# Expert choice in two parts of four tiles, and each layer's first gathered rows in two halves

### What does this kernel compute?

```python
def hier_moe(h, w_group, b_group, w_sub, b_sub, w1, w3, w2):
    p_group = softmax(xf @ w_group + b_group)
    g_w, g_idx = top_k(p_group, 1)
    sub_logits = einsum('td,gde->tge', xf, w_sub) + b_sub
    chosen = sub_logits of group g_idx
    s_w, s_idx = top_k(softmax(chosen), 2)
    gate = g_w * s_w / sum(s_w)
    expert = g_idx * 8 + s_idx
    # each row goes through its two experts, weighted by gate:
    #   (silu(x @ w1[e]) * (x @ w3[e])) @ w2[e]
```

### Which lines change?

The logits of tiles 0 to 3 go to one PSUM bank and those of tiles 4 to 7 to another. VectorE chooses for the first four tiles in three pieces, placed between its other work on the last tiles and in place of the low split of weight piece 0; that split moves behind the tables, beside piece 1's. `route_dve` chooses for the last four. The ranks are made in two banks, those that need only the first part ahead of the second part's mask; the multiplications by the ranks are four instead of two. Each layer's first gathered rows signal after four of eight chunks are turned; both splits are made in halves, and the first four chunks' products wait for the first half alone. VectorE does these ahead of weight piece 2's low split, not behind it. Not shown below: semaphore counts, ScalarE's `route_act` waiting for a mask per four tiles, and the expert tables in the other columns of a bank.

```diff
-ROUTE_MM = TILES // 2 + 4
+EARLY = TILES // 2
+EARLY_FOLDED = 3
+ALL_FOLDED = 6
+ROUTE_MM = 9
...
+    bank, first = (m.ps[0], 0) if 2 * p < EARLY else (m.ps[1], EARLY)
     for k in range(2):
-        t = 2 * p + k
-        last = pe.matmul(m.ps[1][:, t * RP:(t + 1) * RP], m.logit_t[0:LOGITS, k * P:(k + 1) * P],
+        t = 2 * p + k - first
+        last = pe.matmul(bank[:, t * RP:(t + 1) * RP], m.logit_t[0:LOGITS, k * P:(k + 1) * P],
                          m.fold[layer][0:LOGITS, :], start=True, stop=True)
-    if p == TILES // 2 - 1:
+    if 2 * p + 2 in (EARLY, TILES):
...
+    if t == 6:
+        leave_fold(pe, m, s, layer, 0)
     if t >= 4 and t % 2 == 0:
         leave_logits(pe, m, s, layer, (t - 4) // 2)
-    if t >= 5 and t % 2 == 1:
-        leave_fold(pe, m, s, layer, (t - 5) // 2)
     if t == TILES - 1:
+        leave_fold(pe, m, s, layer, 1)
...
+        choice_groups(dve, m, s, layer, 0, step)
...
     leave_scale(dve, m, s, layer, TILES - 1, step)
     leave_lo(dve, m, s, layer, TILES - 2)
+    choice_inside(dve, m, s, 0, step)
     leave_lo(dve, m, s, layer, TILES - 1)
-    split_lo(dve, m, s.w, 0, MOE_AT[layer])
+    choice_experts(dve, m, s, 0, step)
...
+    side, base = m.ps[0], m.ps[1]
+    ranks = choice_ranks(m)
+    n = EARLY * EXPERTS
+
+    def later(t, part, a, b, start, stop):
+        return pe.matmul(ranks[part][:, a * EXPERTS:b * EXPERTS].rearrange("p (u e) -> p u e", e=EXPERTS), m.ones[:],
+                         m.emask[:, t:t + 1, :].to_broadcast([P, b - a, EXPERTS]), start=start, stop=stop)
+
     flat = m.emask[:].rearrange("p t e -> p (t e)")
-    last = pe.matmul(base[:, 0:T_AT], m.before[:], flat, start=True, stop=False)
-    for t in range(TILES - 1):
-        after = TILES - 1 - t
-        last = pe.matmul(base[:, (t + 1) * EXPERTS:T_AT].rearrange("p (u e) -> p u e", e=EXPERTS), m.ones[:],
-                         m.emask[:, t:t + 1, :].to_broadcast([P, after, EXPERTS]), start=False, stop=(t == TILES - 2))
+    pe.wait_ge(s.masked, layer * 4 + 1)
+    pe.matmul(ranks[0], m.before[:], flat[:, 0:n], start=True, stop=False)
+    for t in range(EARLY - 1):
+        later(t, 0, t + 1, EARLY, False, t == EARLY - 2)
+    for t in range(EARLY):
+        later(t, 1, 0, TILES - EARLY, t == 0, False)
+    pe.wait_ge(s.masked, layer * 4 + 2)
+    pe.matmul(ranks[1], m.before[:], flat[:, n:], start=False, stop=False)
+    for t in range(EARLY, TILES - 1):
+        last = later(t, 1, t + 1 - EARLY, TILES - EARLY, False, t == TILES - 2)
     last.then_inc(s.r_mm, 1)
...
+def choice_part(m, part):
+
+    bank, first, n = (m.ps[0], 0, EARLY) if part == 0 else (m.ps[1], EARLY, TILES - EARLY)
+    return slice(first, first + n), n, bank[:, 0:n * RP].rearrange("p (t r) -> p t r", r=RP)
+
+
+def choice_ranks(m):
+
+    return m.ps[0][:, 0:EARLY * EXPERTS], m.tr[1][:, 0:(TILES - EARLY) * EXPERTS]
+
+
+def choice_groups(dve, m, s, layer, part, step):
+
+    ts, n, logit = choice_part(m, part)
+    dve.wait_ge(s.r_mm, layer * ROUTE_MM + (EARLY_FOLDED, ALL_FOLDED)[part])
     group = logit[:, :, 0:NG]
-    step(dve.tensor_reduce(m.gmax[:], group, AX_X, ALU.max))
-    gmax = tiles(m.gmax[:].unsqueeze(2), TILES, NG)
-    step(dve.tensor_tensor(m.gtop[:], group, gmax, ALU.is_equal))
-    step(dve.scalar_tensor_tensor(m.gtop[:], tiles(m.count[:, 0:NG].unsqueeze(1), TILES, NG), -float(NG), m.gtop[:],
-                                  ALU.add, ALU.mult))
-    step(dve.tensor_reduce(m.gfirst[:], m.gtop[:], AX_X, ALU.min))
-    step(dve.tensor_tensor(m.gout[:], m.gtop[:], tiles(m.gfirst[:].unsqueeze(2), TILES, NG), ALU.is_gt))
-    step(dve.scalar_tensor_tensor(m.inside[:].rearrange("p t (g e) -> p t g e", g=NG), tiles(m.gout[:].unsqueeze(3), TILES, NG, NE),
-                                  -3.0e38, logit[:, :, NG:].rearrange("p t (g e) -> p t g e", g=NG), ALU.mult, ALU.add))
-    for t in range(TILES):
+    gmax = tiles(m.gmax[:, ts].unsqueeze(2), n, NG)
+    step(dve.tensor_reduce(m.gmax[:, ts], group, AX_X, ALU.max))
+    step(dve.tensor_tensor(m.gtop[:, ts, :], group, gmax, ALU.is_equal))
+    step(dve.scalar_tensor_tensor(m.gtop[:, ts, :], tiles(m.count[:, 0:NG].unsqueeze(1), n, NG), -float(NG),
+                                  m.gtop[:, ts, :], ALU.add, ALU.mult))
+
+
+def choice_inside(dve, m, s, part, step):
+
+    ts, n, logit = choice_part(m, part)
+    step(dve.tensor_reduce(m.gfirst[:, ts], m.gtop[:, ts, :], AX_X, ALU.min))
+    step(dve.tensor_tensor(m.gout[:, ts, :], m.gtop[:, ts, :], tiles(m.gfirst[:, ts].unsqueeze(2), n, NG), ALU.is_gt))
+    step(dve.scalar_tensor_tensor(m.inside[:, ts, :].rearrange("p t (g e) -> p t g e", g=NG),
+                                  tiles(m.gout[:, ts, :].unsqueeze(3), n, NG, NE), -3.0e38,
+                                  logit[:, :, NG:].rearrange("p t (g e) -> p t g e", g=NG), ALU.mult, ALU.add))
+    for t in range(ts.start, ts.stop):
         last = dve.max(m.cmax[:, t, :], m.inside[:, t, :])
     step(last)
-    for t in range(TILES):
+
+
+def choice_experts(dve, m, s, part, step):
+
+    ts, n, logit = choice_part(m, part)
+    for t in range(ts.start, ts.stop):
         last = dve.max_index(m.cidx[:, t, :], m.cmax[:, t, :], m.inside[:, t, :])
     step(last)
-    step(dve.tensor_copy(m.eid[:], m.cidx[:, :, 0:TOP].rearrange("p t k -> p k t")))
-    dve.tensor_tensor(m.gexp[:], group, gmax, ALU.subtract).then_inc(s.r_act, 1)
-    eid = m.eid[:].rearrange("p k t -> p (k t)")
-    step(dve.tensor_tensor(m.eoh[:], tiles(m.count[:, 0:EXPERTS].unsqueeze(1), n, EXPERTS),
-                           tiles(eid.unsqueeze(2), n, EXPERTS), ALU.is_equal))
-    dve.tensor_tensor(m.emask[:], m.eoh[:, 0:TILES, :], m.eoh[:, TILES:, :], ALU.add).then_inc(s.masked, 1)
-    dve.tensor_scalar(m.cv[:, :, 1, :], m.eoh[:], m.row[:, 0:1], None, ALU.mult)
-    dve.wait_ge(s.r_mm, layer * ROUTE_MM + 6)
-    rank = base[:, 0:T_AT]
-    for k in range(TOP):
-        last = dve.tensor_tensor(m.pick[:, k * TILES:(k + 1) * TILES, :], m.eoh[:, k * TILES:(k + 1) * TILES, :],
-                                 rank.rearrange("p (t e) -> p t e", t=TILES), ALU.mult)
+    step(dve.tensor_copy(m.eid[:, :, ts], m.cidx[:, ts, 0:TOP].rearrange("p t k -> p k t")))
+    last = dve.tensor_tensor(m.gexp[:, ts, :], logit[:, :, 0:NG], tiles(m.gmax[:, ts].unsqueeze(2), n, NG), ALU.subtract)
+    if part == 1:
+        last.then_inc(s.r_act, 1)
+    eoh = m.eoh[:].rearrange("p (k t) e -> p k t e", k=TOP)[:, :, ts, :]
+    step(dve.tensor_tensor(eoh, tiles(m.count[:, 0:EXPERTS].unsqueeze(1).unsqueeze(1), TOP, n, EXPERTS),
+                           tiles(m.eid[:, :, ts].unsqueeze(3), TOP, n, EXPERTS), ALU.is_equal))
+    dve.tensor_tensor(m.emask[:, ts, :], eoh[:, 0], eoh[:, 1], ALU.add).then_inc(s.masked, 1)
+    cv = m.cv[:].rearrange("p (k t) v e -> p k t v e", k=TOP)[:, :, ts, 1, :]
+    dve.tensor_scalar(cv, eoh, m.row[:, 0:1], None, ALU.mult)
+
+
+def route_dve(dve, m, s, layer, step):
+
+    base = m.ps[1]
+    choice_groups(dve, m, s, layer, 1, step)
+    choice_inside(dve, m, s, 1, step)
+    choice_experts(dve, m, s, 1, step)
+    dve.wait_ge(s.r_mm, layer * ROUTE_MM + 7)
+    ranks = choice_ranks(m)
+    for part in range(2):
+        ts = choice_part(m, part)[0]
+        for k in range(TOP):
+            a = slice(k * TILES + ts.start, k * TILES + ts.stop)
+            last = dve.tensor_tensor(m.pick[:, a, :], m.eoh[:, a, :], ranks[part].rearrange("p (t e) -> p t e", e=EXPERTS), ALU.mult)
...
-    split_lo(dve, m, s.w, 1, MOE_AT[layer] + 1)
+    for k in range(2):
+        split_lo(dve, m, s.w, k, MOE_AT[layer] + k)
...
+def turn_first(pe, m, s, layer):
+
+    q, at = s.e, layer * EXPERTS
+    slot = at % q.ring
+    pe.wait_ge(q.xg_full[slot], uses(0, 2, at, q.ring) * 16)
+    pe.wait_ge(q.xt_lo, at + 1)
+    rows = m.xg[:, slot, :].rearrange("p (n c) -> p c n", c=DC)
+    for c in range(DC):
+        last = pe.transpose(m.tr[0][:, c * P:(c + 1) * P], rows[:, c, :], m.ident[:])
+        if c == DC // 2 - 1:
+            last.then_inc(s.part_tr, 1)
+    last.then_inc(q.xt_tr, 1)
+
+
+def first_part(m, part):
+
+    return slice(part * DC // 2, (part + 1) * DC // 2), m.tr[0][:, part * BANK:(part + 1) * BANK].rearrange("p (c n) -> p c n", c=DC // 2)
+
+
+def first_hi(act, m, s, layer):
+
+    q, at = s.e, layer * EXPERTS
+    for part, ready, done in ((0, (s.part_tr, PARTS_TURNED_AT + layer + 1), s.part_hi), (1, (q.xt_tr, at + 1 + q.ring), q.xt_hi)):
+        chunks, turned = first_part(m, part)
+        act.wait_ge(*ready)
+        act.activation(m.xt_hi[:, at % q.ring, chunks], turned, ACT.Copy).then_inc(done, 1)
+
+
+def first_lo(dve, m, s, layer):
+
+    q, at = s.e, layer * EXPERTS
+    for part, ready, done in ((0, (s.part_hi, PARTS_SPLIT_AT + layer + 1), s.part_lo), (1, (q.xt_hi, at + 1), q.xt_lo)):
+        chunks, turned = first_part(m, part)
+        dve.wait_ge(*ready)
```

(79 more changed lines are left out.)

### What does the profiler show before the change?

One profiled execution on the slowest core, in us unless ns is written; L12 is line 12 of the kernel. 1 busy time (PEld: TensorE's weight loads), 2 busy tenths in 40 slices (PEclk: granted clock), 3 DMA queues, 4 the chain that ended last, 5 costly groups with the idle time before them and its releaser, 6 DMA issues.

```text
span 2401.0 us, 32790 instructions
## 1 busy us (share of the span) xinstructions
PE 2265.2 (94%) x11976; PEld 1891.7 (79%) x11976; DVE 1615.0 (67%) x1415; ACT 1271.9 (53%) x1273; POOL 484.4 (20%) x391
## 2 busy tenths in 40 slices
PE   7999999969999999996999999999979999999992
PEld 5878888858888778885999888888857888888781
DVE  5342332578888888886522645665678888888886
ACT  6422231457777777774421211211457777777773
POOL 1200000012322333220000211222013233343220
PEclk9999999989999999998999999999989999999996
DMA  3411201059999999997623321221179999999995
GB/s 121 161 46 36 64 17 49 36 203 361 374 372 371 369 362 376 379 374 244 183 85 105 95 75 57 79 74 40 71 270 376 374 377 371 376 373 361 368 356 218
DMA packets 136191, 540.08 MB, mean 225 GB/s; under 512 B 29648, under 2 KB 62416, under 8 KB 85440
## 3 DMA queue, kind: packets, MB, share of 16 engines
q1 hardware_dynamic: 107760, 470.61, 53.4%
q0 software_dynamic: 28368, 68.61, 8.1%
HBM read 516.06 MB, written 56.62 MB: 239 GB/s over the span
## 4 chain that ended last, share of the span: by engine, by line
PE 61%; DMA 17%; DVE 11%; ACT 6%; issue 5%; SPq 0%; DVEq 0%; ACTq 0%; POOL 0%; POOLq 0%
DMA raw<-in_moe_w_dram 14%; PE ps_pj L471 13%; PE ps_pj L473 13%; PE ps_pj L472 13%; PE ps_tr L471 5%; PE ps_tr L473 5%; PE ps_tr L472 5%; DVE w_lo L445 5%; ACT w_hi L439 5%; PE ps_tr L1797 1%; PE ps_aux L1421 1%; PE ps_tr L1138 1%; DVE x_sb L2115 1%; PE ps_aux L1131 1%; DVE xt_lo L1844 1%
## 5 line engine op out<-in xcount | busy, mean ns | idle before, releaser
L445 DVE TENSOR_TENSOR w_lo<-raw,w_hi 128x2048 fp32r<-128x2048 f32 x424 | 972.6, 2297 | 275.4 <-ACT w_hi L439 271.0
L439 ACT ACTIVATE w_hi<-raw 128x2048 fp32r<-128x2048 f32 x424 | 812.9, 1918 | 355.1 <-DMA raw<-in_moe_w_dram 174.6
L471 PE MATMUL ps_pj<-w_hi,xt_hi 128*128 128x512 f32 x1024 | 412.2, 403 | 5.0 <-DVE xt_lo L1844 4.7
L473 PE MATMUL ps_pj<-w_hi,xt_lo 128*128 128x512 f32 x1024 | 406.1, 397 | 0.0
L472 PE MATMUL ps_pj<-w_lo,xt_hi 128*128 128x512 f32 x1024 | 405.5, 396 | 0.0
L471 PE MATMUL ps_pj<-w_hi,ht_hi 128*128 128x256 f32 x1024 | 294.7, 288 | 1.3 <-ACT v_out L1446 1.3
L472 PE MATMUL ps_pj<-w_lo,ht_hi 128*128 128x256 f32 x1024 | 288.8, 282 | 0.0
L473 PE MATMUL ps_pj<-w_hi,ht_lo 128*128 128x256 f32 x1024 | 288.6, 282 | 0.0
L471 PEld LDWEIGHTS ps_pj<-w_hi,xt_hi 128*128 128x128 f32 x1024 | 194.2, 190 | 50.1 <-DVE xt_lo L1844 5.5
L473 PEld LDWEIGHTS ps_pj<-w_hi,xt_lo 128*128 128x128 f32 x1024 | 193.4, 189 | 46.9
L472 PEld LDWEIGHTS ps_pj<-w_lo,xt_hi 128*128 128x128 f32 x1024 | 193.6, 189 | 43.7
(11 more groups left out here) (270 smaller groups left out, 3217.4 us busy)
## 6 DMA issues: line engine op xcount, KB each, us to landing
raw<-in_moe_w_dram SPq DMA_DIRECT2D x384, 1024.0 KB
raw<-in_sgu_w_in_dram SPq DMA_DIRECT2D x16, 1024.0 KB
raw<-in_gla_w_in_dram SPq DMA_DIRECT2D x8, 1024.0 KB
h_rows<-raw POOLq DMA_DIRECT2D x16, 512.0 KB, 2.9
half<-y_rows SPq DMA_DIRECT2D x16, 512.0 KB, 4.2
v_rows<-v_out POOLq DMA_DIRECT2D x8, 1024.0 KB, 5.1
raw<-in_sgu_w_out_dram SPq DMA_DIRECT2D x8, 1024.0 KB
v_s<-v_rows POOLq DMA_DIRECT2D x8, 1024.0 KB, 5.9
```

The lines of the kernel that those rows point to most:

```text
L439: act.activation(m.w_hi[b % ring][:], m.raw[:, b % RAW, :], ACT.Copy).then_inc(st.hi, 1)
L445: dve.tensor_tensor(m.w_lo[b % ring][:], m.raw[:, b % RAW, :], m.w_hi[b % ring][:].bitcast(F32), ALU.subtract).then_inc(st.split, 1)
L471: pe.matmul(out, hi_l, hi_r, start=first, stop=False)
L473: return pe.matmul(out, lo_l, hi_r, start=False, stop=last)
```

### How long did it take before?

| what | value |
|---|---|
| median of 3 runs | 2406.46 us |
| lowest and highest | 2400.85, 2407.84 us |
| profiled execution, its own time | 2402.66 us |
| its span | 2401.0 us |
| mean granted TensorE clock | 0.976 |
| PE busy | 2265.2 us (94%) |
| DVE busy | 1615.0 us (67%) |
| ACT busy | 1271.9 us (53%) |
| DMA in the expert stages | 9 tenths of busy share, 361 to 379 GB/s in most slices |

### What was predicted before the run?

TensorE was taken as full in both expert stages, DMA at 0.98, so only each stage's first product could move: 3.0 us a layer, 6 in all, 2406.5 - 6 = 2400.4 us; 2395.5 to 2405.5 in 8 cases of 10.

### Faster or slower?

The edit hardly moved the run time (-0.27%).

The changed kernel took 2397.93 us (median of 12 runs, 2391.78 to 2406.81), the kernel before 2406.57 us beside it (12 runs, 2400.85 to 2411.83). The ratio is 0.9973, with a 95% interval of 0.996 to 0.9985: 6.5 us less, 3.6 to 9.6 by the interval. The two medians are 8.6 us apart, which lies inside it. The profiled execution took 2396.18 us, with a span (first to last instruction) of 2394.5 us against 2401.0.

A forecast was written before the change was run, and what follows sets the result against it.

The forecast's parts named there:

- two terms of 3.0: Start of each layer's expert stage: first product near 518.2 instead of 521.2, 3.0 us a layer, 6 in all.
- The choice and the ranks: Routing ahead of the expert stage: the gather's rows are turned about 2.5 us earlier.
- The instructions issued once for each tile: Choice on VectorE: instructions issued once per tile, 0.85 and 1.40 us, halve; 1.1 us off.
- the wider ones: Choice on VectorE: the wider instructions, together with a start 0.4 us earlier, give 1.0 us more.
- The rank products: Ranks in the routing: products fall from 0.76 us to about 0.3; four pick multiplications for two give 0.1 back.
- The choice for the first four tiles: VectorE before the last fold: the early half goes into its waits for ScalarE and the moved weight split's place.
- The start of the choice: VectorE after the last fold: the choice starts 0.4 us earlier without the weight split ahead of it.
- two weight splits owed: VectorE after routing: two splits of 2.29 us, gates and a 0.94 us pause; free for the low part near 517.5.
- The half's low part: First gathered rows on VectorE: the first half's low part takes about 0.65 us, before the first product.
- The halves: First gathered rows: turning in halves would give 2 us more, but VectorE owes two weight splits instead of one.
- The gain is kept: Expert stage: first weight buffer used up 3 us earlier, so the loads filling the DMA start earlier too.
- The rival: Expert stage: first weight slot free near 512.9 instead of 500.3, a 2.8 us load delays it; 2412 us; slower 0.06.

### Why was the prediction right?

The main cause: each layer's first expert product starts about 3 us earlier, and the DMA-filled stage behind it keeps that. The routing is done about 2 us sooner, and VectorE makes the first rows' low part ahead of a weight split and in halves. Counted from the point where the mixer's rows of tile 5 are added, the last one that the change leaves alone, the first product came 2.75 us earlier in layer 0 (39.34 us instead of 42.09) and 3.16 in layer 1 (39.10 instead of 42.26). These are 5.9 us, and the two kernels timed beside each other differ by 6.5 (3.6 to 9.6). The prediction was 6 us, in two terms of 3.0. (2406.5 less 6 is 2400.5; it has 2400.4.) The path and the total were right, but some terms within it were off, one was missing, and they partly made up for each other.

- **The choice and the ranks bring the gathered rows about 2.5 us forward.** It was less. Counted from the mixer's last addition, that of tile 7, the row table was written 2.40 us earlier in layer 0, and the rows were turned 2.19 us earlier (2.50 in layer 1). But that addition itself began 0.39 us later in each layer, since the first fold of the logits stands later in TensorE's order; the prediction put nothing for that. (Every kernel measured with that fold moved had the 0.39, those without it did not.) What is left is 1.80 and 2.11 us.
- **The instructions issued once for each tile halve, and the wider ones give a part too.** The eight `cmax` on the chain (each tile's largest logits) took 0.85 us and the four 0.48, their places (`cidx`) 1.40 and 0.76: 1.0 us, where 1.1 was put. Of the operations on all tiles the wide ones shrank (`eoh` from 0.61 to 0.34 us, `inside` from 0.43 to 0.30), the small ones hardly: finding the first group (`gfirst`) went from 0.19 us for 32 elements to 0.17 for 16. The Trainium skill, VectorE: DVE Perf Modes, section "The TRN2 errata — SBUF-src ops pay a fixed extra latency per instruction", says that such an operation has a cost that does not depend on its size. This trace agrees: half the elements took away 0.02 us of the 0.19. The mask of all tiles was done 1.82 us earlier, counted from the last addition, where 2.1 was put. The rank products made up for it: those behind the mask took 0.46 us instead of 1.16, 0.7 less, where the prediction, which left out the first of the eight, had 0.5.
- **The choice for the first four tiles fits into VectorE's waits.** Nearly: the last tile's low part started 0.14 us later, and so did everything up to the last fold (10.41 against 10.27 us after the last addition). The start of the choice was put 0.4 us earlier and was 0.24 (11.32 to 11.08 us), because the last fold now ends later; with the 0.39 from above it was 0.15 us later.
- **VectorE, with two weight splits owed, is free near 517.5 and the first product starts near 518.2.** On the clock of the trace before that is 29.3 us from the last addition; measured were 29.20 and 28.97. With the 0.39 it is 518.5 in layer 0. With the low split of weight piece 1 moved behind the first rows too, the first product came 0.87 us earlier still in layer 0, with the rows no earlier, so it was VectorE's queue that it had waited for. The half's low part took 0.70 us, put at 0.65.
- **The halves would give 2 us more where VectorE is not owing.** With the halves and their place ahead of piece 2's split put into the kernel before alone, the first product came 1.91 and 2.05 us earlier and the kernel took 4.1 us less (1.0 to 7.2).
- **The gain is kept, since the first buffer and the loads come earlier too.** ScalarE's first split of a weight piece that waits for a buffer started 5.27 us after the first product in the kernel before and 5.06 in the changed one, so it moved with it. The DMA's share over the 39 us from each first product went from 0.88 to 0.96, and from 600 to 1100 us it was 0.98 in both. With the first product delayed by 8.7 and 8.6 us the kernel took 12.0 us more than before, 18.5 more than changed. The rival, a late first slot whose 1 MB load lengthens the stage and 2412 us in all, did not come about: ScalarE waited for no load in the first 40 us of layer 0's stage, and for one in layer 1's, for 1.1 us (0.3 in the kernel before).

What the prediction did not say is that the two parts need each other. With the choice in two parts alone the row table was written 2.4 us earlier in layer 0, and the kernel was not faster (ratio 1.0005, 0.9993 to 1.0018): the low part of the rows stood behind three weight splits on VectorE. The deferred load that it feared is real, too, only one step on. With piece 1's split deferred as well, ScalarE waited 6.7 us for loads in 45 us. The first products came 7.9 us earlier in the two layers together than in the kernel before, and the time showed 4.6 (1.9 to 7.2).

### What carries over to other kernels?

Work taken out of one place of an in-order queue is owed at another. Before a chain is shortened, list what stands in the queue of the engine that ends it: here 2.4 us of earlier routing were worth nothing until the rows' low part was put ahead of the third weight split. Splitting a step over two halves helps what is issued once per tile, and little where the operation is so small that its size hardly counts. A split that also frees a load slot can be deferred as long as the load has slack. With one split deferred ScalarE waited for a load once in the first 40 us of a stage or not at all (1.1 us at most); with the second deferred too it waited seven times in layer 0. And before a time is counted from some event, check that the change left that event alone: the one used first here had moved by 0.39 us, and so the gain looked 0.8 us larger than it was.

### What did the runs show of the hardware?

The wait that a timeline row names can be wrong when the engine is busy with instructions that are not counted: the row gave 0.95 us to ScalarE's high part, which had ended 0.88 us earlier. The same pause, 0.94 to 0.95 us in layer 0, stands between the gates and whatever comes next in four kernels (a weight split, or the rows' low part), and it begins where VectorE reads the number of overflow blocks; the chain of the changed kernel gives 0.55 us of it to a single piece of that line. In layer 1 it was 0.70 us in the changed kernel. TensorE's granted clock was 0.50 from 512 to 521 us in both traces, the lower of its two levels, with TensorE busy 1.97 of these 9 us in the kernel before. The first ten products of layer 0's expert stage there, and the first nine in the changed kernel, ran at that level, 0.43 us apart, before they were 0.23 apart; bringing them 2 to 3 us forward hardly changed that.
